# First attention mixer of a two-layer decoder: the position bias added by VectorE in float32 instead of by TensorE in two bfloat16 parts

## Chip, cores and metric

One Trainium2 chip, all 8 cores, one sequence of the batch on each. The metric is device microseconds of the slowest core, from start to end of the program; lower is better. Each core has TensorE (PE, with weight loads as PEld), VectorE (DVE), ScalarE (ACT), GpSimd (POOL) and the DMA queues that SyncE (SPq) and GpSimd (POOLq) issue. Each engine takes its instructions in order and waits on semaphores.

## The reference

Two layers. Each normalizes x, projects it, runs three causal token mixers side by side, merges them by gates, and adds the result and a per-layer embedding. This is the first mixer, with 4 heads of two maps each (S = 2048, head size 64, values 128 wide):

```python
def block(i):                       # 128 queries against all keys up to them
    s = jnp.einsum('bqhmd,bkhmd->bhmqk', qb, kf) * scale
    rel = (q0 + jnp.arange(Q_BLOCK))[:, None] - k_idx[None, :]
    bias = jnp.moveaxis(table[t5_bucket(rel)][..., :DA_HEADS], -1, 0)
    s = jnp.where(rel >= 0, s + bias[None, :, None], NEG)
    pm = jax.nn.softmax(s, axis=-1)
    w = pm[:, :, 0] - lam * pm[:, :, 1]
    return jnp.einsum('bhqk,bkhe->bqhe', w.astype(v.dtype), v)
```

From a distance of 128 on, all keys share one bucket, and a constant does not change a softmax. So only the last 256 keys of a block of queries (its own 128 and the 128 in front) need a bias, taken relative to that constant. The second mixer has 8 heads with no bias, the third 8 heads with a window of 128 and a bias.

## The kernel before

Everything is in one Python program that emits the five engines' instruction lists by hand. After a set-up (constants, normalization and transposes of x, bias tables, first projections) each layer has three stages, and all engines meet at the end of each: attention (all three mixers), gated merge, output and embedding.

**Jobs.** The attention stage is a list of 224 jobs: 64 of the first mixer ("a": 4 heads x 16 blocks of 128 queries), 128 of the second, 32 of the third. The blocks of a head come as 8, 0, 9, 1, ... 15, 7 (`tile_of`). A block i has (i+1)*128 key columns. `pieces` cuts these into pieces of at most 1024 columns, which is two PSUM banks of 512 float32: for the first mixer first both maps of columns 0 to 1023, then both maps of the rest. One piece lies in a pair of banks; there are two pairs.

**TensorE** (`pe_attention`, `scores`) does, for each job in order, the scores of its pieces, then the product of the probabilities with the values of a job that lies 4 jobs back (L849), and between pieces the projections of later heads that `spread` has laid there (L686, L692, L699, L706 and others), in proportion to the pieces' widths. In heads 0 and 1 the scores of both maps are computed together (L793), the two maps in the two pairs, so the next piece waits until both pairs have been read. In heads 2 and 3 each map is a piece of its own (L818), and the pairs alternate. The bias of the last 256 columns is added in PSUM by matmuls with an identity: its table is kept as two bfloat16 parts (high and low), so each bank that holds biased columns gets two matmuls (L805 in heads 0 and 1, L822 in heads 2 and 3). Before the scores TensorE waits until the minima have been taken from that pair.

**VectorE** (`minima`, L1161) moves each piece to SBUF and takes the row minimum with it in one instruction (scores are computed negated, so this is the softmax maximum). The minimum of the second piece starts from that of the first. After the instruction comes a read of the accumulator (DVE_READ_ACCUMULATOR). Between jobs it merges the outputs of two jobs (L1180 to L1187).

**ScalarE** (`probs`, L978) takes the exponential of a whole row, map 0 then map 1, with the last minimum as bias, and moves the projections out of PSUM. **SyncE** then has each map's probabilities transposed by DMA (L1740), and in head 2 also the latent tiles of the second mixer (L1751). **GpSimd** forms the gates from the projections (L1489 to L1505) and issues the weight loads.

**Third mixer.** Its VectorE instruction (L1137, shown by the profile as CUSTOM_DVE_ANT_0) already adds a float32 bias from SBUF as it takes the minimum.

**Bias tables.** In the set-up TensorE reverses the tables with a matmul (L593), VectorE negates them and adds the mask (`read_table`, L1304), ScalarE rounds the first mixer's four to the high part (`first_part`, L1026), and VectorE forms the low part (`second_part`, L1310). The stage's end is a wait of all engines (L577, L578) for each other.

## Time and profile before

| | |
|---|---|
| median of 3 runs | 2515.8 us (2513.25 to 2757.85) |
| the profiled execution | 2515.83 us |
| its span, slowest of 8 cores (core 5) | 2513.9 us |
| spans of the 8 cores | 2493.5 to 2513.9 us |
| busy TensorE, VectorE, ScalarE, GpSimd | 82%, 53%, 53%, 45% of the span |
| mean busy share of 16 DMA engines | 75% (56.1% and 18.5% on two queues) |

Times in the profile are microseconds from the span's start; the time of an execution is 1.9 us above its span. A matmul's duration in a row contains its way through the array, and matmuls overlap; what one costs is read from the start of one to the start of the next. PEclk is the granted TensorE clock as a share of the full 2.4 GHz, averaged over the stretch, and it moves between that and 1.2 GHz.

### The profile page before, as it was taken

What the parts mean: (1) busy time and instruction counts of PE and PEld (TensorE: products, weight loads), DVE (VectorE), ACT (ScalarE), POOL (GpSimd) and SP (SyncE); (2) the same over time, 40 slices, a digit from 0 to 9 for tenths busy, and PEclk for the clock granted to TensorE, in tenths of its full rate; (3) what the DMA queues carried; (4) which work ended last, traced back from release to release, by engine and by line L of the source; (5) the groups of instructions that cost most, each with busy time, mean ns of one, the idle gap of its engine ahead of it and who ended that gap; (6) DMA issues with size and microseconds to landing.
All of it is one profiled execution on the core that took longest, in us unless ns stands there. A gap on an engine that the chain in (4) does not pass through costs nothing.

```text
span 2513.9 us, 50731 instructions; the slowest of 8 cores (2493.5 to 2513.9 us)
## 1 busy us (share of the span) xinstructions
PE 2056.3 (82%) x14842; PEld 1125.2 (45%) x14842; DVE 1333.4 (53%) x3244; ACT 1332.0 (53%) x2690; POOL 1133.0 (45%) x2070
## 2 busy tenths in 40 slices
PE   1688998777779689998778889886777876999897
PEld 0254555444455334443333555553544533444343
DVE  3246666677656722223563566667677464222265
ACT  3356775677767612223444677676777663222243
POOL 3143645643353345544660655364524423555342
PEclk9899998888789689999998999997979876999999
DMA  9849987789979956533965788888999797476144
GB/s 226 127 77 138 143 138 143 115 142 171 160 130 130 182 71 75 64 49 120 189 151 92 115 134 129 145 141 137 157 170 154 116 170 117 43 82 82 55 143 147
DMA packets 970949, 318.51 MB, mean 127 GB/s; under 512 B 925580, under 2 KB 954680, under 8 KB 970296
## 3 DMA queue, kind: packets, MB, share of 16 engines
q1 hardware_dynamic: 828432, 264.52, 56.1%
q0 software_dynamic: 140672, 49.16, 18.5%
q8 instruction: 126, 2.06, 0.4%
q10 hardware_dynamic: 1576, 1.59, 0.3%
q14 instruction: 143, 1.17, 0.2%
HBM read 137.81 MB, written 25.18 MB: 65 GB/s over the span
## 4 chain that ended last, share of the span: by engine, by line
PE 47%; SPq 14%; issue 10%; DMA 9%; DVE 8%; POOL 6%; ACT 5%; POOLq 1%; DVEq 0%; ACTq 0%
PE ps L610 13%; SPq L1740 9%; DMA arena<-arena 8%; PE ps L617 7%; DVE arena L1161 4%; PE ps L686 4%; PE ps L656 3%; PE ps L699 3%; PE ps L629 3%; PE ps L818 2%; PE ps L692 2%; ACT arena L978 2%; PE ps L849 2%; SPq L1853 1%; POOLq L577 1%
## 5 line engine op out<-in xcount | busy, mean ns | idle before, releaser
L1161 DVE TENSOR_SCALAR_CACHE_REDUCE arena<-ps 128x1024 f32<-128x1024 f32 (+7 forms) x512 | 494.7, 987 | 326.3 <-PE ps L825 88.9
L610 PE MATMUL ps<-arena 128*128 128x512 bf16 x1536 | 366.7, 382 | 14.7 <-SPq L577 14.7
L818 PE MATMUL ps<-arena 96*128 96x512 bf16 (+1 forms) x960 | 298.9, 387 | 94.8 <-DVE arena L1161 90.8
L984 ACT ACTIVATE arena<-arena 128x1152 bf16<-128x1152 f32 (+15 forms) x256 | 306.4, 1198 | 127.7 <-DMA arena<-arena 87.5
L978 ACT ACTIVATE arena<-arena 128x1152 bf16<-128x1152 f32 (+15 forms) x256 | 305.7, 1197 | 86.4 <-DVE arena L1161 78.2
L1337 DVE SCALAR_TENSOR_TENSOR arena<-arena,ps 128x512 f32<-128x512 f32 x192 | 132.0, 687 | 386.7 <-ACT arena L1045 383.6
L1045 ACT ACTIVATE arena<-ps 128x512 f32<-128x512 f32 x192 | 114.6, 597 | 416.7 <-PE ps L617 416.7
L1161 DVE TENSOR_SCALAR_CACHE_REDUCE arena<-ps,arena 128x128 f32<-128x128 f32 (+7 forms) x256 | 206.2, 816 | 165.3 <-PE ps L805 63.1
L1489 POOL TENSOR_TENSOR arena<-arena 128x512 f32<-128x512 f32 x96 | 121.8, 1269 | 297.2 <-ACT arena L917 296.8
L699 PE MATMUL ps<-arena 128*128 128x256 bf16 x1536 | 201.0, 289 | 48.0 <-DMA arena<-w_in 23.2
L610 PEld LDWEIGHTS ps<-arena 128*128 128x128 bf16 x1536 | 150.9, 98 | 198.3 <-issue 19.4
L686 PE MATMUL ps<-arena 128*128 128x512 bf16 x832 | 211.1, 403 | 17.3 <-DMA arena<-arena 10.8
L617 PE MATMUL ps<-arena 128*128 128x512 bf16 x768 | 198.2, 381 | 0.0
L699 PEld LDWEIGHTS ps<-arena 128*128 128x128 bf16 x1536 | 155.1, 103 | 84.6 <-issue 56.3
L1683 POOL TENSOR_TENSOR arena<-arena 128x512 f32<-128x512 f32 x64 | 81.6, 1276 | 192.2 <-DVE arena L1337 192.2
L849 PE MATMUL ps<-arena 128*128 128x128 bf16 x2176 | 156.1, 230 | 5.1 <-DVE arena L1187 4.2
L818 PEld LDWEIGHTS ps<-arena 96*128 96x128 bf16 (+1 forms) x960 | 74.1, 101 | 191.4 <-issue 177.4
L849 PEld LDWEIGHTS ps<-arena 128*128 128x128 bf16 x2176 | 144.2, 104 | 10.6 <-issue 6.0
L857 PE MATMUL ps<-arena 128*128 128x64 bf16 x2176 | 117.7, 203 | 23.2 <-DMA arena<-arena 19.8
L969 ACT ACTIVATE arena<-arena 128x256 bf16<-128x256 f32 x256 | 108.1, 497 | 49.7 <-DVE arena L1137 27.0
L686 PEld LDWEIGHTS ps<-arena 128*128 128x128 bf16 x832 | 80.3, 102 | 118.0 <-issue 47.8
L629 PE MATMUL ps<-arena 128*128 128x512 bf16 x512 | 120.4, 391 | 15.3 <-POOLq L577 9.3
(187 smaller groups left out, 3509.6 us busy)
## 6 DMA issues: line engine op xcount, KB each, us to landing
arena<-w_in POOLq DMA_DIRECT2D x68, 256.0 KB, 5.7
arena<-x SPq DMA_DIRECT2D x32, 512.0 KB, 10.7
arena<-arena SPq DMA_TRANSPOSE x716, 3.9
x_scr<-arena SPq DMA_DIRECT2D x16, 512.0 KB, 3.4
arena<-x_scr SPq DMA_DIRECT2D x16, 512.0 KB, 4.3
out<-arena SPq DMA_DIRECT2D x16, 512.0 KB, 3.2
u_scr<-arena SPq DMA_DIRECT2D x14, 512.0 KB, 3.5
arena<-u_scr SPq DMA_DIRECT2D x14, 512.0 KB, 6.9
```

The source lines that it names most:

```text
L610: pe.matmul(PS(pg), WG[wb][:, kc, br, :], hT[:, kc, tb * 512:(tb + 1) * 512], start=kc == 0, stop=kc == 7)
L617: mm = pe.matmul(PS(pg + 1), WB[wb][:, kc, br, :], uT[:, UPLACE[br * 4 + kc], tb * 512:(tb + 1) * 512], start=kc == 0, stop=kc == 3)
L629: mm = pe.matmul(PS(2 * (t % 2) + half), y2[:, kc, t * 128:(t + 1) * 128], wout[:, kc, half * 512:(half + 1) * 512], start=kc == 0, stop=k ...
L686: mm = pe.matmul(PS(b), w[:, kc, :], hT[:, kc, tb * 512:(tb + 1) * 512], start=kc == 0, stop=kc == 7)
L699: mm = pe.matmul(PS(b)[:, t2 * 256:(t2 + 1) * 256], hT[:, kc, t * 128:(t + 1) * 128], Wz[:, kc, :], start=kc == 0, stop=kc == 7)
L818: mm = pe.matmul(ps[:, 0:b - a], q, kr[hd % 2][p0:p0 + K, a:b], start=True, stop=True)
L849: mm = pe.matmul(PS(bank)[:, k * 128:(k + 1) * 128], pt[:, j, :], v_all[hd // 2][:, j, (hd % 2) * 128:(hd % 2 + 1) * 128], start=j == 0, s ...
L978: act.activation(out=PBV(n, m)[:, 0:N], in_=SB[s_slots(n)[m]][:, 0:N], func=AF.Exp, scale=-1.0, bias=mn[:, 4 * (n % 4) + 2 * m + (last // ...
L984: act.activation(out=PB[slot4(n)][:, 0:N], in_=SB[s_slots(n)[0]][:, 0:N], func=AF.Exp, scale=-1.0, bias=mn[:, 4 * (n % 4) + last:4 * (n % ...
L1161: dve.tensor_scalar(out=buf[:, c0:c0 + w], in0=PSP((pair + 2 * p) % 4)[:, 0:w], scalar1=0.0, scalar2=start, op0=ALU.add, op1=ALU.min, accu ...
L1337: dve.scalar_tensor_tensor(out=pr[n % 6], in0=Tsb[n % 2], scalar=1.0, in1=PS(2 * (n % 4) + 1), op0=ALU.add, op1=ALU.mult).then_inc(s_ac.h, ...
L1740: sp.dma_start_transpose(out=PTV(n, m), in_=PBV(n, m)[:, 0:pt_blocks(n) * 128]).then_inc(s_PT[k].h, s_PT[k].mark(l, n, m, by=16))
```

## The change

For the first mixer TensorE computes the scores only. VectorE takes the columns of a piece in up to two instructions: the far columns with the plain minimum as before, and the last 256 with the instruction of the third mixer, which adds the bias in float32 from one table. The new function `reductions` gives them in order: in heads 0 and 1 (`step` 2) the far parts of both maps, then the near parts of both; in heads 2 and 3 far and near of one map, then of the other. Each of them starts from the minimum of the one before on the same map and waits for it. The block with 9 x 128 columns is cut at 896 instead of 1024. In the set-up the identity that reverses the tables is negated, VectorE writes each table with one instruction, and ScalarE's rounding and VectorE's low part are gone. The row of minima has 32 columns instead of 16, and the buffers behind it lie 64 bytes further on.

```diff
@@ pieces
-    return [(m, c0, min(1024, n - c0)) for c0 in range(0, n, 1024) for m in range(2 if st == "a" else 1)]
+    if st == "b":
+        return [(0, c0, min(1024, n - c0)) for c0 in range(0, n, 1024)]
+    first = 896 if n == 1152 else min(n, 1024)
+    return [(m, c0, w) for c0, w in ((0, first), (first, n - first)) if w > 0 for m in range(2)]
+
+
+def reductions(job):
+    st, hd, s = job
+    if st == "b":
+        return [(p, 0, c0, c0 + w, False) for p, (_, c0, w) in enumerate(pieces(job))]
+    near = max(0, (tile_of(st, s) - 1) * 128)
+    out = []
+    ps = pieces(job)
+    step = 2 if hd < 2 else 1
+    for p0 in range(0, len(ps), step):
+        for p in range(p0, p0 + step):
+            m, c0, w = ps[p]
+            if c0 < near:
+                out.append((p, m, c0, min(near, c0 + w), False))
+        for p in range(p0, p0 + step):
+            m, c0, w = ps[p]
+            if c0 + w > near:
+                out.append((p, m, near, c0 + w, True))
+    return out
@@ buffers
-    bA = b16(2, 4, 256)
+    bA = f32(4, 256)
-    mn = f32(16)
+    mn = f32(32)
@@ scores, heads 0 and 1
-                        if half == last and c0 + w <= (i - 1) * 128:
+                        if half == last:
                             mm.then_inc(s_S.h, s_S.mark(l, n, p + mp))
-                if c0 + w > (i - 1) * 128:
-                    for mp in range(2):
-                        for half in range(last + 1):
...
-                                for part in range(2):
-                                    mm = pe.matmul(PS((pair + 2 * mp) % 4 + half)[:, near - a:b - a], ident, bA[:, part, hd, near - (i - 1) * 128:b - (i - 1) * 128],
-                                                   start=False, stop=True, skip_group_check=True)
-                        mm.then_inc(s_S.h, s_S.mark(l, n, p + mp))
@@ scores, heads 2 and 3
-                    if st == "a":
-                        for part in range(2):
-                            mm = pe.matmul(ps[:, near - a:b - a], ident, bA[:, part, hd, near - (i - 1) * 128:b - (i - 1) * 128],
-                                           start=False, stop=True, skip_group_check=True)
@@ minima
-            for p, (m, c0, w) in enumerate(pieces(JOBS[n])):
+            todo = reductions(JOBS[n])
...
+                    start = min_col(n, m, came[m] - 1)
+                    dve.wait_ge(s_T.h, s_T.at(*before[m]))
...
+                if near:
+                    ins = dve.tensor_tensor_reduce(out=out, in0=ps, in1=bA[:, hd, 256 - (b - a):256], scale=1.0, scalar=start,
+                                                   op0=ALU.add, op1=ALU.min, accum_out=min_col(n, m, came[m]))
+                else:
+                    ins = dve.tensor_scalar(out=out, in0=ps, scalar1=0.0, scalar2=start, op0=ALU.add, op1=ALU.min,
+                                            accum_out=min_col(n, m, came[m]))
@@ set-up, ScalarE
-        def first_part(hd):
-            act.wait_ge(s_bc.h, s_bc.at(hd, "read"))
-            act.activation(out=bA[:, 0, hd, :], in_=tb0[hd % 4], func=AF.Identity, bias=cbias[:, hd:hd + 1]).then_inc(s_bh.h, s_bh.mark(hd))
@@ set-up, VectorE
+            if hd < 4:
+                ins = dve.scalar_tensor_tensor(out=bA[:, hd, :], in0=PS(6 + hd % 2)[:, 0:256], scalar=cbias[:, hd:hd + 1], in1=maskAC[:, 0, :],
+                                               op0=ALU.add, op1=ALU.add)
+            else:
+                ins = dve.tensor_tensor(out=bC0[:, hd - 4, :], in0=PS(6 + hd % 2)[:, 0:256], in1=maskAC[:, 1, :], op=ALU.add)
-        def second_part(hd):
...
@@ host_consts
-    J = np.ascontiguousarray(np.eye(128, dtype=np.float32)[::-1])
+    J = np.ascontiguousarray(-np.eye(128, dtype=np.float32)[::-1])
```

How the instructions move is seen in three places. The first is TensorE at the start of head 0, blocks 8 and 0. L793 are scores, L805 the bias matmuls, L692 projections. Before:

```order
L686 MATMUL ps<-arena 128x512 x16
L793 MATMUL ps<-arena 128x512 x4
L805 MATMUL ps<-arena 128x128 x4
L692 MATMUL ps<-arena 128x512 x32
L793 MATMUL ps<-arena 128x128 x2
L805 MATMUL ps<-arena 128x128 x4
```

And of the changed kernel, where L822 are the scores, L715 and L721 the projections:

```order
L715 MATMUL ps<-arena 128x512 x16
L822 MATMUL ps<-arena 128x512 x2
L822 MATMUL ps<-arena 128x384 x2
L721 MATMUL ps<-arena 128x512 x32
L822 MATMUL ps<-arena 128x256 x2
L822 MATMUL ps<-arena 128x128 x2
```

The bias matmuls are gone and the cut of block 8 has moved; the projections stand where they stood.

The second is VectorE in head 0, blocks 12 and 4. L1161 is the minimum, x2 are the two maps. Before:

```order
L1161 TENSOR_SCALAR arena<-ps 128x1024 x2
L1161 TENSOR_SCALAR arena<-ps,arena 128x640 x2
L1161 TENSOR_SCALAR arena<-ps 128x640 x2
L1180 COPY arena<-ps 128x256
L1181 RECIPROCAL arena<-arena 128x2
```

And of the changed kernel, where L1173 is the plain minimum and L1170, an ISA instruction, the one with the bias (its second row, with one column, reads the accumulator):

```order
L1173 TENSOR_SCALAR arena<-ps 128x1024 x2
L1173 TENSOR_SCALAR arena<-ps,arena 128x384 x2
L1170 ISA arena<-ps,arena 128x256
L1170 ISA arena 128x1
L1170 ISA arena<-ps,arena 128x256
L1170 ISA arena 128x1
L1173 TENSOR_SCALAR arena<-ps 128x384 x2
L1170 ISA arena<-ps,arena 128x256
L1170 ISA arena 128x1
L1170 ISA arena<-ps,arena 128x256
L1170 ISA arena 128x1
```

Each reduction that holds biased columns has become a shorter one, with one of 256 columns behind both maps.

The third is VectorE where the maps are pieces of their own, a block of 14 x 128 columns. Before, the second pieces of both maps stand side by side:

```order
L1161 TENSOR_SCALAR arena<-ps 128x1024 x2
L1161 TENSOR_SCALAR arena<-ps,arena 128x768 x2
L1161 TENSOR_SCALAR arena<-ps 128x768 x2
L1180 COPY arena<-ps 128x256
L1181 RECIPROCAL arena<-arena 128x2
```

And of the changed kernel:

```order
L1173 TENSOR_SCALAR arena<-ps 128x1024 x2
L1173 TENSOR_SCALAR arena<-ps,arena 128x512
L1170 ISA arena<-ps,arena 128x256
L1170 ISA arena 128x1
L1173 TENSOR_SCALAR arena<-ps,arena 128x512
L1170 ISA arena<-ps,arena 128x256
L1170 ISA arena 128x1
```

Here the reduction with the bias stands right behind the one whose minimum it takes as its start.

## Rows read from the trace of the kernel before

**Rows 1.** Busy us (instructions) of each engine, granted clock, DMA share, GB/s, by stretch.

```profile
98.00:190.00 92.00, 79.30 (x557) 44.83 (x558) 39.99 (x104) 53.45 (x114) 35.90 (x31) 0.92 0.59 88
190.00:281.00 91.00, 75.95 (x723) 48.84 (x722) 62.83 (x156) 65.75 (x141) 44.56 (x68) 1.00 0.98 148
281.00:372.00 91.00, 89.03 (x743) 49.55 (x743) 58.04 (x151) 69.11 (x216) 40.02 (x73) 1.00 0.85 131
372.00:461.00 89.00, 73.73 (x602) 47.41 (x599) 56.45 (x137) 57.53 (x123) 49.18 (x95) 0.87 0.73 135
...
158.00:170.00 12.00, 11.12 (x111) 8.53 (x109) 6.17 (x12) 6.23 (x19) 10.82 (x10) 1.00 0.43 87
...
386.00:398.00 12.00, 9.94 (x76) 6.96 (x76) 6.03 (x18) 5.05 (x9) 3.14 (x5) 0.64 0.66 106
```

**Rows 2.** TensorE's waits for VectorE, heads 0 to 3: us, times, longest.

```profile
PE ps L793 <- DVE arena L1161: 7.8, 7, 3.1
...
PE ps L793 <- DVE arena L1161: 14.4, 14, 1.8
...
PE ps L818 <- DVE arena L1161: 0.8, 2, 0.5
...
PE ps L818 <- DVE arena L1161: 14.5, 13, 2.4
```

**Rows 3.** The chain of waits from 281 to 372 us, by line.

```profile
by line: SPq L1740 31.6%; SPq L1751 17.4%; issue 11.7%; DMA arena<-arena 10.3%; PE ps L849 5.6%; PE ps L706 4.9%; PE ps L818 3.5%; DVE arena L1161 3.2%; ACT arena L978 2.6%; PE ps L822 2.2%; PE ps L686 1.9%; ACT arena L932 1.6%; SPq L1775 1
```

**Rows 4.** The bias matmuls of heads 0 and 1, line 805: ns min/median/max, first and last start.

```profile
L805 PE MATMUL ps<-arena x304: 219/272/314, 99.5 to 1508.1; 128*128 128x256 bf16 x96, 128*128 128x128 bf16 x56
```

**Rows 5.** Timeline of head 1, a last piece of 768 columns: start, us, engine, line.

```profile
251.67 0.50 PE L793 MATMUL ps<-arena 64*128 64x512 bf16 x4 [0.95 <-DVE arena L1161]
...
252.11 0.61 PE L805 MATMUL ps<-arena 128*128 128x256 bf16 x4
...
252.55 1.50 PE L849 MATMUL ps<-arena 128*128 128x128 bf16 x24
252.69 1.02 DVE L1161 TENSOR_SCALAR_CACHE_REDUCE arena<-ps,arena 128x768 f32<-128x768 f32 x1 [1.17 <-PE ps L805]
...
253.63 0.08 DVE L1161 DVE_READ_ACCUMULATOR arena<-ps,arena 128x1 f32 x1
253.63 1.01 DVE L1161 TENSOR_SCALAR_CACHE_REDUCE arena<-ps,arena 128x768 f32<-128x768 f32 x1
```

**Rows 6.** Timeline of head 0, a first piece, scores without bias.

```profile
125.12 0.61 PE L793 MATMUL ps<-arena 64*128 64x512 bf16 x4
...
125.91 1.23 DVE L1161 TENSOR_SCALAR_CACHE_REDUCE arena<-ps 128x1024 f32<-128x1024 f32 x1 [3.43 <-PE ps L793]
```

**Rows 7.** Timeline of VectorE in the third mixer.

```profile
800.08 0.48 DVE L1137 CUSTOM_DVE_ANT_0 arena<-ps,arena 128x255 f32<-128x255 f32 x1
...
800.49 0.48 DVE L1137 CUSTOM_DVE_ANT_0 arena<-ps,arena 128x255 f32<-128x255 f32 x1
```

**Rows 8.** Groups by shape: the plain reduction; busy us, mean ns, idle before.

```profile
L1161 DVE TENSOR_SCALAR_CACHE_REDUCE arena<-ps 128x1024 f32<-128x1024 f32 x288 | 345.8, 1220 | 131.2 <-PE ps L818 49.7 <-PE ps L793 31.4 <-PE ps L825 19.6
...
L1161 DVE TENSOR_SCALAR_CACHE_REDUCE arena<-ps 128x512 f32<-128x512 f32 x32 | 21.6, 686 | 17.8 <-PE ps L822 5.5 <-PE ps L825 4.6 <-PE ps L805 4.2
```

**Rows 9.** Timeline of VectorE in the second mixer, both pieces of one job.

```profile
499.61 1.22 DVE L1161 TENSOR_SCALAR_CACHE_REDUCE arena<-ps 128x1024 f32<-128x1024 f32 x1
500.76 0.08 DVE L1161 DVE_READ_ACCUMULATOR arena<-ps 128x1 f32 x1
500.96 1.15 DVE L1161 TENSOR_SCALAR_CACHE_REDUCE arena<-ps,arena 128x896 f32<-128x896 f32 x1
```

**Rows 10.** The chain of waits across the end of the set-up.

```profile
73.62 24.55 POOLq L577
```

**Rows 11.** VectorE's low parts of the tables: ns min/median/max, first and last start.

```profile
L1310 DVE SCALAR_TENSOR_TENSOR arena<-arena x4: 476/480/484, 66.1 to 72.4; 128x256 bf16<-128x256 f32 x4
```

**Rows 12.** Timeline of TensorE in head 3.

```profile
386.42 3.62 PE L849 MATMUL ps<-arena 128*128 128x128 bf16 x32
```

69 lines of the change are left out of this document (29 added, 40 removed).

## The prediction

> **What bounds the kernel now.** I read first the busy time by stretch, since the change touches only the first mixer, and its end has to be looked for there. The mixer runs from 98 to 461 us in layer 0 and takes as much in layer 1, some 726 us of the 2513.9. The four stretches of [rows 1] are its four heads in layer 0, 91 us each. In all of them TensorE is the fullest engine (76 to 89 us of 91), VectorE has 40 to 63, ScalarE 53 to 69. The granted TensorE clock is 1.00 in heads 1 and 2, 0.92 and 0.87 in heads 0 and 3.
>
> Then the waits of TensorE by head [rows 2]. It waits for VectorE 7.8 us in head 0, 14.4 in head 1, 0.8 in head 2 and 14.5 in head 3. So most pieces are TensorE's to end: it comes late to the next scores because it does products and projections in order, and VectorE waits for it. About a third are VectorE's: TensorE stands before the scores until the minima have emptied the bank. Last, the chain of waits in head 2: half of it is the DMA queue of SyncE (31.6 and 17.4%) [rows 3], which hands out the transposes one behind the other.
>
> **Part 1, TensorE loses the bias matmuls.** There are 304 in heads 0 and 1 over both layers [rows 4], and as many in heads 2 and 3, which have the same blocks: 76 in each head of each layer. Their mean of 0.27 us is latency, so the cost is taken from starts. In heads 0 and 1 a job has four of 128x256: the first starts at 252.11, the next other matmul at 252.55 [rows 5], so 0.44 us. Jobs whose last 256 columns straddle a bank have eight of 128x128, taken as the same 0.44, the one-block job four, at half. A head has 15 such jobs at 0.44 and one at 0.22: 6.8 us, times 8 is 54.6 us at the full clock. In heads 2 and 3 the same work falls as 0.22 per map.
>
> **Part 2, VectorE starts earlier.** In [rows 5] the scores of a 768-column piece start at 251.67 and the minimum at 252.69, 1.02 us later. Where there are scores alone it starts 0.18 us behind the end of their row (125.12 plus 0.61, then 125.91) [rows 6]. By that it would have started at 251.67 + 0.50 + 0.18 = 252.35, that is 0.34 us earlier. For heads 2 and 3, with half the bias matmuls per map, I take 0.22.
>
> **Part 3, VectorE gets more to do.** In 12 of 16 jobs, for each map, one reduction becomes two: the far columns as before, the last 256 with the fused add and minimum. A 255-column fused one of the third mixer starts 0.41 us behind the one in front of it, at 800.49 behind 800.08 [rows 7]. The 256 columns that the plain reduction no longer covers are worth (1220 - 686)/512 = 1.04 ns each [rows 8], 0.27 us. So a split costs 0.41 - 0.27 = 0.14 us. In heads 2 and 3 the near reduction stands right behind the far one and waits for its minimum. The second mixer has that wait today: a plain reduction starts 0.20 us behind the start of the accumulator read on which it waits (500.76, 500.96) [rows 9], where one that doesn't wait starts with it (253.63, 253.63) [rows 5]. In heads 0 and 1 the other map's reduction lies between and covers it. So 0.14 us there and 0.34 in heads 2 and 3: 2 layers x 2 heads x 12 jobs x 2 maps = 96 splits each, 13.4 + 32.6 = 46 us. The jobs of one and two blocks have a fused reduction in place of the plain one, 32 in all. A plain one needs 0.08 us and 1.04 ns a column from start to start (1.15 for 1024, 499.61 to 500.76) [rows 9], 0.35 for 256 against 0.41: 0.06 each, 2 us. Jobs of nine and ten blocks keep their number. VectorE: +48 us in all. Its bounds: nothing (all in today's idle time) to 48. The Trainium skill has a rule on this wait: "VectorE: DVE Perf Modes", section "The DRAIN you can't avoid", says that a semaphore between VectorE instructions costs nothing extra, as the drain is there anyway. By that rule alone VectorE would gain 29 us instead of 48; [rows 9] doesn't agree for a wait on an accumulator, by 0.20 us each, and I go by the row.
>
> **Part 4, ScalarE's first exponential comes later in heads 0 and 1.** Map 0's minimum is ready today after one reduction, and ScalarE takes the exponential of map 0 while VectorE does map 1. Now it is ready after far 0, far 1 and near 0. With w the columns of the last piece that is later by the far reduction of map 1 (0.08 + 1.04 x (w - 256)/1000) and 0.14, less the 0.34 of part 2. Over w = 384 to 1024 the mean is 0.55 + 0.14 - 0.34 = 0.35 us; map 1's is ready 0.06 us earlier. Two exponentials in a row start 0.35 us later: 48 jobs, 17 us if each is paid. ScalarE has 20 to 40% idle time in [rows 1], so I take a quarter, 4 us, inside the terms below.
>
> **Part 5, the set-up.** Four VectorE instructions of 0.48 us go, and four ScalarE ones, and the first head's tables are ready sooner. The stage's end waits for GpSimd's queue: 24.55 us of the chain from 73.62 on [rows 10], and the last of these four starts at 72.4 [rows 11]. Cover 25 us, gain 0. The first job of a head is cut at 896 instead of 1024 columns: 896 plus 256 against 1024 plus 128, the same sum. All later buffers move by 64 bytes; no row prices that, I take 0 (either side within a us or two).
>
> **The sum, by head and layer.** A piece that TensorE ends gains the matmuls (0.44, or 0.22 per map); one that VectorE ends gains the earlier start less the split: 0.34 - 0.28 = 0.06 in heads 0 and 1, 0.22 - 0.34 = -0.12 per map in heads 2 and 3.
> - Head 0: 7 waits for VectorE, so some 10 jobs at 0.44 = 4.4. But GpSimd's gate products fill it from 158 to 182 us (10.8 of 12 us in the first half of that) [rows 1]. I take 3.
> - Head 1: 14 of 24 pieces are VectorE's; some 8 last pieces at 0.44 and the rest at 0.06: 4, less ScalarE's 1: 3.
> - Head 2: all at 0.44, 6.8 us. The queue's transposes are half of layer 0's chain and are not shortened. I take 4.5 as a mean of both layers.
> - Head 3: 13 waits, about 10 on last pieces: -1.2; 22 at 0.22: +4.8. VectorE has less slack left after that (57 + 9 of 89 us). I take 2.5.
>
> That is 13 us a layer, 26 us, from which I take 4 for stretches in which TensorE now idles longer and runs at the low clock. **Forecast: 22 us less.** The profiled execution took 2515.83 us (span 2513.9 and 1.9 around it), the median is 2515.8: the same, so 2494 us.
>
> **Rival 1: the clock takes it back.** From 386 to 398 us, in head 3, the granted clock is 0.64 [rows 1], a mixture of the levels of 1.2 and 2.4 GHz. There 32 products of 128x128 took 3.62 us [rows 12], 113 ns each, while 24 took 1.50 in head 1 [rows 5], 63 ns each: 1.6 us lost in one group. Less work on TensorE and longer waits for VectorE make such stretches likelier. Two more such groups in each of 8 heads cost 2 x 1.6 x 8 = 26 us, all that the sum above gives: 2516 us. For: heads 0 and 3 are already at 0.92 and 0.87. Against: head 1 waits 14.4 us and stays at 1.00. The Trainium skill, "TensorE: Matmul & The Clock Gate", section "Part 1: The HAM clock gate", states the rule that the throttled clock is the default state and activity releases it; it speaks against any change that only thins out TensorE.
>
> **Rival 2, slower: VectorE and ScalarE carry the first mixer.** One mechanism: the minimum arrives later and the exponential behind it, and TensorE's cut falls into time in which it waits for these anyway. Price: 17 us (part 4 in full) and 0.12 x 96 = 12 us for heads 2 and 3: 2515.8 + 29 = 2545 us. It decides from the point where TensorE waits for VectorE or ScalarE in nearly all pieces instead of a third. For: VectorE ends a third now, and gets 48 us. Against: in head 2 TensorE has 89.0 of 91 us and waits 0.8.
>
> **Rival 3, faster: TensorE bounds all of it.** All 54.6 us, at the mean clock of some 0.95: 57 us, 2459 us. For: the 1.00 clock with 89 of 91 us in head 2. Against: [rows 2], head 1 and 3.
>
> **How the numbers follow.** Forecast 0.52, rival 1 0.20, rival 2 0.17, rival 3 0.11. Eight in ten need the forecast with its own spread (2478 to 2508), rival 1 and half of each outer case: 2467 to 2533. Faster by over 2% means under 2465.5: about half of rival 3 and nothing else, 0.07. Slower by over 2% is over 2566, beyond even rival 2: 0.02. 2% is about what a measurement of this kernel can tell from no change. Within: 0.91.
>
> **What would show it.** TensorE's busy time less by some 60 to 90 us in the page's sum of latencies, and no bias matmuls; VectorE's more by about 50 us or over (its row counts overlapping reads); a fused 128x256 at 0.48 us; starts 0.20 us behind the read in heads 2 and 3. Heads 0 to 3 shorter by 3, 3, 4.5 and 2.5 us each; the second and third mixers, the merge and the output stage as long as before. Waits of TensorE for VectorE above 60 us instead of 37.5 in layer 0's mixer, with granted clocks under 0.85 in heads 1 and 2, mean rival 1 or 2; a fused instruction over 0.6 us, or a head longer than now, makes the forecast wrong.

## The result and the profile after

The changed kernel takes 2505.33 us (median of 8 executions, 2498.31 to 2697.58) against 2515.62 for the kernel before on the same chip: a ratio of 0.9955, with a 95% interval of 0.9935 to 0.9974; it compares the executions that were not disturbed. On 2514 us that is 11 us less (7 to 16 by the interval), half of the 22 that were forecast. It lies in the forecast's range, and within the 2% that count as no change. The profiled execution took 2502.1 us, its span is 2500.5 (core 2).

The page of the changed kernel, busy time of each engine:

```profile
PE 2020.2 (81%) x14234; PEld 1087.1 (43%) x14234; DVE 1362.3 (54%) x3624; ACT 1325.8 (53%) x2686; POOL 1136.6 (45%) x2070
```

The page of before has 14842 matmuls in 2056.3 us of TensorE, and 1333.4 us of VectorE. So the 608 bias matmuls are gone, with 36 us of busy time (60 to 90 were forecast; the rest of the rows got longer, since the clock below is lower), and VectorE has 29 us more where 50 or over were forecast. Its busy time counts two overlapping instructions once and holds none of the waits on the accumulator, so it shows only a part of what the split costs.

The four stretches of [rows 1] are not quite the heads: by the table below the heads of the kernel before are 101, 77, 91 and 85 us long, not 91 each. So both kernels are cut here into stretches as long as their heads: busy us (instructions) of PE, PEld, DVE, ACT and POOL, clock, DMA share, GB/s. (TensorE's first scores of heads 1, 2 and 3 stand at 205.0, 280.4 and 372.4 us before and at 197.6, 271.6 and 360.7 after, up to 8 us behind these bounds.) The kernel before:

```profile
98.00:200.00 102.00, 89.30 (x634) 50.02 (x635) 46.49 (x119) 59.18 (x130) 37.45 (x35) 0.93 0.67 93
200.00:277.00 77.00, 62.63 (x619) 41.65 (x617) 54.22 (x139) 56.02 (x119) 39.36 (x61) 1.00 0.95 151
277.00:368.00 91.00, 88.35 (x725) 48.65 (x723) 58.87 (x152) 69.46 (x212) 43.29 (x75) 1.00 0.84 129
368.00:454.00 86.00, 70.91 (x583) 45.66 (x580) 54.12 (x134) 55.00 (x122) 43.80 (x90) 0.86 0.76 141
```

The changed kernel:

```profile
94.00:190.00 96.00, 80.81 (x532) 42.25 (x529) 48.26 (x154) 58.34 (x129) 35.90 (x31) 0.92 0.63 97
190.00:267.00 77.00, 59.56 (x566) 36.97 (x565) 58.45 (x187) 55.46 (x119) 39.12 (x63) 0.98 0.99 151
267.00:354.00 87.00, 78.85 (x603) 40.96 (x602) 61.10 (x201) 67.02 (x210) 43.20 (x76) 0.96 0.84 130
354.00:440.00 86.00, 68.79 (x569) 43.72 (x567) 59.35 (x185) 57.42 (x127) 46.52 (x93) 0.80 0.89 149
```

VectorE and TensorE are now about equally full in head 1 (58 and 60 of 77 us, where they had 54 and 63), and the granted clock has fallen in every head: by 0.01 in head 0, to 0.98 and 0.96 in heads 1 and 2 where it was 1.00, to 0.80 in head 3 where it was 0.86. TensorE's waits for VectorE in these stretches of the kernel before are 7.8, 14.4, 1.5 and 14.5 us, so the reading of [rows 2] by head stands.

TensorE's matmul groups from 98 to 440 us, idle time and its releasers at the row's end, which answer to [rows 2]. L836 are the scores of heads 2 and 3, L822 those of heads 0 and 1:

```profile
L836 PE MATMUL ps<-arena 64*128 64x512 bf16 (+3 forms) x156 | 43.5, 386 | 21.4 <-DVE arena L1173 16.4 <-DVE arena L1170 4.6
...
L822 PE MATMUL ps<-arena 64*128 64x512 bf16 (+3 forms) x156 | 23.1, 356 | 26.7 <-DVE arena L1173 13.3 <-DVE arena L1170 13.0
```

TensorE waits 47.3 us for VectorE (16.4 + 4.6 + 13.3 + 13.0), where the same stretch of before gives 37.6 (and the whole mixer 37.5 by [rows 2]): 10 us more in one layer.

Three pieces of VectorE's timeline show the new instructions. First head 1, where far and near parts of both maps alternate:

```profile
254.40 0.89 DVE L1173 TENSOR_SCALAR_CACHE_REDUCE arena<-ps,arena 128x640 f32<-128x640 f32 x1 [0.88 <-PE ps L822]
...
255.21 0.88 DVE L1173 TENSOR_SCALAR_CACHE_REDUCE arena<-ps,arena 128x640 f32<-128x640 f32 x1
...
256.01 0.48 DVE L1170 CUSTOM_DVE_ANT_0 arena<-ps,arena 128x256 f32<-128x256 f32 x1
...
256.42 0.48 DVE L1170 CUSTOM_DVE_ANT_0 arena<-ps,arena 128x256 f32<-128x256 f32 x1
256.82 0.08 DVE L1170 DVE_READ_ACCUMULATOR2_ANT arena<- 128x1 f32 x1
```

A fused one starts 0.41 us after the one in front and takes 0.48, both as forecast from [rows 7]. VectorE's idle time ahead of the last piece is 0.88 us; in [rows 5] it was 1.17. Next head 3, where the near part stands right behind its far part:

```profile
423.45 0.88 DVE L1173 TENSOR_SCALAR_CACHE_REDUCE arena<-ps,arena 128x640 f32<-128x640 f32 x1
424.25 0.08 DVE L1173 DVE_READ_ACCUMULATOR arena<-ps,arena 128x1 f32 x1
424.48 0.48 DVE L1170 CUSTOM_DVE_ANT_0 arena<-ps,arena 128x256 f32<-128x256 f32 x1
```

The start at 424.48 lies 0.23 us behind that of the accumulator read (0.20 forecast from [rows 9]; in head 1 it is 0.00).

For the time of a head the eight cores' traces were taken: from the start of its first exponential to that of the next head's, the median of the cores, in us, for each layer. The last column is the shortest and longest core of the changed kernel. This table is worked out, it is no view of the profile; its sizes are good to about 1 us in heads 0 to 2 and 2 us in head 3 and the second mixer, as e7 and e9 below, which repeat one kernel or the other, show.

| stage | before | after | change | forecast | cores, after |
|---|---|---|---|---|---|
| head 0, layers 0 and 1 | 100.6, 100.4 | 97.7, 98.1 | -2.9, -2.3 | -3 | 97.3-100.1, 97.2-99.9 |
| head 1 | 76.7, 76.9 | 76.4, 76.5 | -0.3, -0.4 | -3 | 76.3-78.1, 75.1-79.2 |
| head 2 | 90.9, 90.9 | 87.4, 89.6 | -3.5, -1.3 | -4.5 | 87.0-88.2, 88.3-90.2 |
| head 3 | 85.4, 85.2 | 83.6, 84.1 | -1.8, -1.1 | -2.5 | 83.5-85.6, 81.2-85.3 |
| second mixer | 322.2, 320.8 | 326.5, 322.5 | +4.3, +1.7 | 0 | 323.3-329.8, 319.1-326.4 |

The eight heads together went from 707.0 to 693.4 us, 13.6 less, where the forecast had 26. The missing part lies mostly in head 1 (5.3 of it) and in head 2 of layer 1 (3.2). The second mixer took 6.0 us more and the rest of the program 5.5 less; both are about what repeats of one kernel differ by, and that they cancel is chance.

### The profile page after: what moved, and what is told of

It reads as the page before. It is cut to its first block, busy times and chain, and to the rows that moved or that the text cites. A ratio compares the mean times of both kernels' runs of the same rounds, so it can differ in the third digit from the quotient of the medians.

```text
span 2500.5 us, 50263 instructions; the slowest of 8 cores (2484.3 to 2500.5 us)
## 1 busy us (share of the span) xinstructions
PE 2020.2 (81%) x14234; PEld 1087.1 (43%) x14234; DVE 1362.3 (54%) x3624; ACT 1325.8 (53%) x2686; POOL 1136.6 (45%) x2070
## 4 chain that ended last, share of the span: by engine, by line
PE 47%; issue 12%; DVE 10%; SPq 10%; DMA 9%; POOL 6%; ACT 4%; POOLq 1%; DVEq 1%; ACTq 0%
PE ps L639 13%; DMA arena<-arena 8%; SPq L1751 7%; PE ps L646 7%; DVE arena L1173 4%; PE ps L715 4%; PE ps L685 4%; PE ps L728 3%; PE ps L658 3%; PE ps L836 3%; PE ps L862 2%; PE ps L721 2%; POOL arena L1500 1%; POOLq L606 1%; DVE arena L1140 1%
## 5 line engine op out<-in xcount | busy, mean ns | idle before, releaser
L1173 DVE TENSOR_SCALAR_CACHE_REDUCE arena<-ps 128x1024 f32<-128x1024 f32 (+1 forms) x480 | 457.0, 972 | 260.1 <-PE ps L836 97.1
L836 PE MATMUL ps<-arena 96*128 96x512 bf16 (+1 forms) x960 | 306.8, 406 | 104.6 <-DVE arena L1173 90.1
L639 PE MATMUL ps<-arena 128*128 128x512 bf16 x1536 | 365.9, 381 | 14.6 <-SPq L606 14.6
L997 ACT ACTIVATE arena<-arena 128x1152 bf16<-128x1152 f32 (+15 forms) x256 | 306.2, 1197 | 132.8 <-DMA arena<-arena 88.6
L1173 DVE TENSOR_SCALAR_CACHE_REDUCE arena<-ps,arena 128x128 f32<-128x128 f32 (+2 forms) x224 | 168.3, 759 | 125.7 <-PE ps L838 61.0
L639 PEld LDWEIGHTS ps<-arena 128*128 128x128 bf16 x1536 | 150.8, 98 | 197.5 <-issue 18.2
L715 PE MATMUL ps<-arena 128*128 128x512 bf16 x832 | 218.3, 413 | 20.8 <-DMA arena<-arena 11.8
L646 PE MATMUL ps<-arena 128*128 128x512 bf16 x768 | 197.3, 379 | 0.0
L728 PEld LDWEIGHTS ps<-arena 128*128 128x128 bf16 x1536 | 151.1, 102 | 90.3 <-issue 64.5
L862 PE MATMUL ps<-arena 128*128 128x128 bf16 x2176 | 163.0, 236 | 12.0 <-DMA arena<-arena 6.9
L836 PEld LDWEIGHTS ps<-arena 96*128 96x128 bf16 (+1 forms) x960 | 72.6, 103 | 205.4 <-issue 194.4
L862 PEld LDWEIGHTS ps<-arena 128*128 128x128 bf16 x2176 | 141.6, 106 | 45.3 <-issue 41.1
L1170 DVE CUSTOM_DVE_ANT_0 arena<-ps,arena 128x256 f32<-128x256 f32 (+1 forms) x256 | 114.2, 466 | 70.3 <-PE ps L822 28.6
L870 PE MATMUL ps<-arena 128*128 128x64 bf16 x2176 | 123.3, 207 | 24.2 <-DMA arena<-arena 20.9
L715 PEld LDWEIGHTS ps<-arena 128*128 128x128 bf16 x832 | 81.0, 104 | 131.2 <-issue 64.3
L982 ACT ACTIVATE arena<-arena 128x256 bf16<-128x256 f32 x256 | 108.5, 497 | 51.1 <-DMA arena<-arena 26.6
```

The lines of the kernel that those rows point to most:

```text
L639: pe.matmul(PS(pg), WG[wb][:, kc, br, :], hT[:, kc, tb * 512:(tb + 1) * 512], start=kc == 0, stop=kc == 7)
L646: mm = pe.matmul(PS(pg + 1), WB[wb][:, kc, br, :], uT[:, UPLACE[br * 4 + kc], tb * 512:(tb + 1) * 512], start=kc == 0, stop=kc == 3)
L715: mm = pe.matmul(PS(b), w[:, kc, :], hT[:, kc, tb * 512:(tb + 1) * 512], start=kc == 0, stop=kc == 7)
L728: mm = pe.matmul(PS(b)[:, t2 * 256:(t2 + 1) * 256], hT[:, kc, t * 128:(t + 1) * 128], Wz[:, kc, :], start=kc == 0, stop=kc == 7)
L836: mm = pe.matmul(ps[:, 0:b - a], q, kr[hd % 2][p0:p0 + K, a:b], start=True, stop=True)
L862: mm = pe.matmul(PS(bank)[:, k * 128:(k + 1) * 128], pt[:, j, :], v_all[hd // 2][:, j, (hd % 2) * 128:(hd % 2 + 1) * 128], start=j == 0, s ...
```

## The experiments

Two theories stood at the start. A: TensorE's cut is worth more than the total shows, and the split of VectorE's reductions takes the rest back. B: the low clock takes it back (the prediction's rival 1). Ratios below are against the kernel before, run on the same chip; microseconds are (ratio - 1) x 2514. The sum over heads is that of the table above, 707.0 us for the kernel before and 693.4 for the changed one. The waits are of the slowest core; the stretch holds the whole mixer in the faster kernels and ends some us before it in the slower ones.

| run | ratio (95%) | us | eight heads, us | TensorE's wait for VectorE, 98 to 440 us |
|---|---|---|---|---|
| changed kernel | 0.9955 (0.9935 to 0.9974) | -11 | 693.4 | 47.3 |
| e1_pe_alone | 0.9900 (0.9881 to 0.9919) | -25 | 675.1 | 36.0 |
| e2_split_alone | 1.0075 (1.0059 to 1.0091) | +19 | 728.0 | 42.7 |
| e3_map_by_map | 1.0022 (1.0005 to 1.0040) | +6 | 708.1 | 52.8 |
| e4_filler | 1.0004 (0.9991 to 1.0018) | +1 | 708.5 | 38.5 |
| e5_both_far_first | 0.9964 (0.9952 to 0.9976) | -9 | 695.8 | 47.4 |
| e6_no_split | 0.9889 (0.9872 to 0.9906) | -28 | 673.8 | 36.7 |
| e7_shift | 0.9997 (0.9984 to 1.0010) | -1 | | |
| e8_zero_table | 0.9934 (0.9918 to 0.9950) | -17 | 684.3 | 39.5 |
| e9_change_again | 0.9959 (0.9945 to 0.9973) | -10 | 692.1 | |
| e10_large_unsplit | 0.9896 (0.9881 to 0.9912) | -26 | 682.8 | 43.8 |
| e11_zeros_in_front | 0.9936 (0.9916 to 0.9955) | -16 | 681.8 | |
| e12_next_table | 0.9934 (0.9909 to 0.9959) | -17 | 683.8 | 41.8 |

**e1_pe_alone: the kernel before without the bias matmuls of the first mixer** (the bias and the causal mask are left out of it).

```diff
-                        if half == last and c0 + w <= (i - 1) * 128:
+                        if half == last:
                             mm.then_inc(s_S.h, s_S.mark(l, n, p + mp))
-                if c0 + w > (i - 1) * 128:
...
-                    if st == "a":
-                        for part in range(2):
-                            mm = pe.matmul(ps[:, near - a:b - a], ident, bA[:, part, hd, near - (i - 1) * 128:b - (i - 1) * 128],
-                                           start=False, stop=True, skip_group_check=True)
-                    else:
+                    if st == "b":
```

> The kernel before without the first mixer's bias matmuls, and nothing on VectorE changed, so the bias and the causal mask of the first mixer are left out. Theory A (VectorE's splits and ScalarE's later start ate the gain): with them gone the whole gain shows, 35 to 50 us less than before, heads 1 and 3 shorter by 4 us or more each, and the granted clock hardly moves. Theory B (the low clock ate it): the gain stays at 10 to 25 us, and the granted clock falls in heads 0 to 3 as in the changed kernel, to under 0.98 in heads 1 and 2 and under 0.82 in head 3.

25 us less: under A's 35, at the top of B's 10 to 25. The cut is worth 25 us, and not 54.6, with VectorE's work as it was. The windows of its layer 0:

```profile
94.00:190.00 96.00, 78.23 (x528) 41.28 (x529) 43.71 (x115) 58.10 (x129) 35.90 (x31) 0.94 0.61 95
190.00:267.00 77.00, 61.44 (x569) 37.83 (x568) 55.42 (x141) 56.38 (x121) 39.38 (x64) 0.96 1.01 157
267.00:354.00 87.00, 76.92 (x637) 41.68 (x635) 56.34 (x152) 68.59 (x211) 44.18 (x76) 1.00 0.77 126
354.00:440.00 86.00, 67.13 (x535) 42.21 (x533) 52.67 (x135) 56.26 (x127) 46.49 (x93) 0.78 0.93 150
```

The clock has fallen here as in the changed kernel (averaged over the cores 0.93, 0.99, 0.97 and 0.80 in the four heads, against 0.93, 0.98, 0.97 and 0.78), with no split in it. So TensorE's thinner work lowers it, and a kernel with this clock can still be 14 us faster than the changed one. So each theory has a half right: the heads are A's, the clock is B's. By head it gained 2.9 and 4.9 us in head 0, 4.7 in head 1 in both layers, 0.8 and 2.2 in head 2, 6.0 and 5.7 in head 3: the heads 1 and 3, in which the prediction counted the most waits for VectorE, gain the most.

Where the rest of the 54.6 us went is seen in part. Over both layers TensorE waits 26.6 us for ScalarE in the first mixer (it stands before a projection until its PSUM bank is emptied), against 11.2 in the kernel before, and 57.0 us for VectorE against 59.6 (medians of the eight cores). In head 2 the chain of waits, which answers to [rows 3], is SyncE's queue as it was before:

```profile
by line: SPq L1725 32.2%; SPq L1736 23.0%; DMA arena<-arena 10.0%; issue 8.9%; PE ps L834 6.5%; PE ps L686 6.2%; PE ps L807 3.1%; SPq L1760 2.4%; PE ps L706 1.6%; POOL arena L1477 1.5%; POOL arena L1480 1.5%; DVE arena L1146 1.2%; SPq L1766
```

L1725 and L1736 are the transposes, 55% of the chain, where [rows 3] has 49. [Rows 3] is one core, though: on cores 1 and 3 of the same execution TensorE's lines are 84 and 78% of that chain, and head 2 takes the same 91 us. Before, the two chains were about as long as each other; the change shortens one of them.

**e2_split_alone: the kernel before with `reductions`, both parts plain, bias matmuls kept.**

```diff
+            todo = reductions(JOBS[n])
...
+                ins = dve.tensor_scalar(out=out, in0=ps, scalar1=0.0, scalar2=start, op0=ALU.add, op1=ALU.min,
+                                        accum_out=min_col(n, m, came[m]))
```

> The kernel before with VectorE's reductions cut into far and near (both plain), TensorE's bias matmuls kept. Same result as before. Theory A: slower than before by 15 to 30 us, of the 46 us of new VectorE time. Theory B: slower by under 8 us, in time in which VectorE waited for TensorE anyway; the granted clock as before (1.00 in heads 1 and 2) or lower by under 0.01.

19 us more, where the second instruction and the waits add up to 46 by the prediction. Two fifths of the split's time is paid while TensorE still has the bias matmuls, and the two parts alone give -25 + 19 = -6 us, near the -11 measured together. A holds so far.

**e3_map_by_map: the changed kernel with the order of heads 2 and 3 in heads 0 and 1 too,** so that each near part waits on its own far part. Nothing else differs.

```diff
-    step = 2 if hd < 2 else 1
+    step = 1
```

> The changed kernel with far and near of one map together in heads 0 and 1 too. Map 0's minimum is then ready some 0.5 us earlier, for 0.20 us of wait on VectorE in each of 96 places. If ScalarE's later start costs (theory A, its ScalarE half), heads 0 and 1 get 1 to 3 us shorter each; if it costs nothing, they get longer by 0 to 3 us each (up to 12 us in all for 19 us of new waits).

Head 1 of layer 0, VectorE: the same 0.22 us between the start of the read and that of the fused one.

```profile
247.34 0.62 DVE L1173 TENSOR_SCALAR_CACHE_REDUCE arena<-ps,arena 128x384 f32<-128x384 f32 x1 [0.77 <-PE ps L822]
247.89 0.08 DVE L1173 DVE_READ_ACCUMULATOR arena<-ps,arena 128x1 f32 x1
248.11 0.48 DVE L1170 CUSTOM_DVE_ANT_0 arena<-ps,arena 128x256 f32<-128x256 f32 x1
248.52 0.08 DVE L1170 DVE_READ_ACCUMULATOR2_ANT arena<- 128x1 f32 x1
248.52 0.61 DVE L1173 TENSOR_SCALAR_CACHE_REDUCE arena<-ps,arena 128x384 f32<-128x384 f32 x1
```

There are 96 such places more (192 in the trace, where the changed kernel has 96), 96 x 0.20 = 19 us, or 22 with the 0.22 to 0.23 that the trace shows. The time rose by 17 (0.9955 to 1.0022; the intervals leave 10 to 24), and heads 0 and 1 by 2.8 and 3.4 us in layer 0 and by 2.5 and 5.1 in layer 1: 13.8 us by the table's measure. So some 6 to 9 tenths of what VectorE loses here are paid, by the table half of it in head 0 and 6 to 9 tenths in head 1. ScalarE has the first map's minimum earlier in this order, and the heads got longer all the same. What this may have given back is inside the few us of the wait that aren't paid, so part 4 of the prediction (4 us) isn't excluded, but it isn't where the time goes.

**e4_filler: the changed kernel with TensorE kept busier.** The first product of a block is computed four times more into the same place, and then written over by the true one.

```diff
+                    for extra in range(4):
+                        pe.matmul(PS(bank)[:, k * 128:(k + 1) * 128], pt[:, 0, :],
+                                  v_all[hd // 2][:, 0, (hd % 2) * 128:(hd % 2 + 1) * 128], start=True, stop=True)
```

> The changed kernel, with four copies of the first product matmul (128x128) of each map in front of each product of the first mixer: about the TensorE work that the change took out, 0.45 us a job, but off the way from the scores to VectorE. The result is the same. Theory B: the granted clock comes back to 0.98 or more in heads 1 and 2 and over 0.84 in head 3, and the time stays within 5 us of the changed kernel's or gets shorter. Theory A: the clock doesn't matter, and where TensorE ends the pieces the filler costs 10 to 25 us.

The clock came back: averaged over the cores 0.97, 0.99, 0.99 and 0.86 in layer 0, against 0.93, 0.98, 0.97 and 0.78 in the changed kernel and 0.95, 1.00, 1.00 and 0.88 before. The kernel got 12 us slower, back to where the kernel before stands. So the work that holds the clock up costs at least what the clock gives. This run doesn't price the clock by itself, since it adds work; e1 and e6, with the low clock and 25 and 28 us less, say that the clock isn't what ate the gain. A bound on it comes from the traces: in the two first mixers TensorE is busy at the lower level for 56 us in the kernel before, 103 in the changed one, 92 in e1 and 93 in e6 (medians of the cores). A product takes 113 ns in a stretch with a low clock ([rows 12]) and 63 in one without. If work at the lower level takes twice as long and all of it lay on the path, the lower clock would be worth at most (103 - 56)/2 = 23 us in the changed kernel and 18 in e1, and at most 5 of the 17 us between the changed kernel and e6. B falls as the cause of what the changed kernel lacks against e1 and e6; what the clock costs in all three is not shown.

**e5_both_far_first: the order of heads 0 and 1 in heads 2 and 3 too,** `step = 2`.

> The changed kernel with its order of heads 0 and 1 (far parts of both maps, then the near parts of both) in heads 2 and 3 as well, so that no near reduction stands right behind the far one whose minimum it starts from. Theory A (the waits on the accumulator are what the split costs, as e3_map_by_map showed for heads 0 and 1, where 96 of them were worth some 17 us): heads 2 and 3 get shorter by 3 to 5 us each per layer, 10 to 18 us less in all, so 0.993 to 0.996 against the changed kernel, some 2490 us, about 0.989 to 0.992 against the kernel before. Theory B (in heads 2 and 3 each map's scores are a piece of their own and TensorE lays projections between them, so the near reduction of map 0 now waits behind the scores of map 1, and the pair of banks comes free later): TensorE's wait for VectorE grows by 0.2 us or more a job, heads 2 and 3 get no shorter or up to 5 us longer each, the ratio against the kernel before 0.996 to 1.003.

No gain: 0.9964 against 0.9955, and heads 2 and 3 at 88.7 and 85.3 us in layer 0 and 88.6 and 85.2 in layer 1, within 2 us of the changed kernel's. Head 3 of layer 0:

```profile
429.00 0.08 DVE L1173 DVE_READ_ACCUMULATOR arena<-ps,arena 128x1 f32 x1
429.93 0.88 DVE L1173 TENSOR_SCALAR_CACHE_REDUCE arena<-ps,arena 128x640 f32<-128x640 f32 x1 [0.85 <-PE ps L836]
430.74 0.08 DVE L1173 DVE_READ_ACCUMULATOR arena<-ps,arena 128x1 f32 x1
430.74 0.48 DVE L1170 CUSTOM_DVE_ANT_0 arena<-ps,arena 128x256 f32<-128x256 f32 x1
```

The wait on the accumulator is gone (the near part starts with the read, at 430.74), but the near part of the first map now stands behind the second map's scores, for which VectorE waits 0.85 us here, as the run's theory B had it. That TensorE would wait longer for VectorE, as B also had it, didn't come (47.4 against 47.3 us). In heads 2 and 3 the order gave no cover.

**e6_no_split: each biased piece in one fused instruction,** the table replaced by stand-in numbers.

```diff
+    return [(p, m, c0, c0 + w, c0 + w > near) for p, (m, c0, w) in enumerate(pieces(job))]
...
-                    ins = dve.tensor_tensor_reduce(out=out, in0=ps, in1=bA[:, hd, 256 - (b - a):256], scale=1.0, scalar=start,
+                    ins = dve.tensor_tensor_reduce(out=out, in0=ps, in1=vf32(0, 8192)[:, 1024 * hd:1024 * hd + b - a], scale=1.0, scalar=start,
```

> Timing only: the changed kernel with each piece of the first mixer taken by one reduction (plain if no column of it has a bias, fused if any has), so nothing is split; the fused one reads stand-in numbers as its bias table, so bias and mask of the first mixer are wrong. Theory A (the split alone eats most of TensorE's gain, 19 us of 25 as e2_split_alone and e1_pe_alone have it): the time comes to that of e1_pe_alone, 2485 to 2495 us, ratio against the kernel before 0.988 to 0.992. Rival (it is the fused instruction itself, slower per column or late to begin, that costs, not the second instruction and the wait behind it): the time stays near the changed kernel's, 2500 to 2510 us, ratio 0.994 or above, and the fused row of 1024 columns takes clearly over the plain one's 1.22 us.

28 us less, the same as e1 within the intervals. Its rows by shape:

```profile
L1162 DVE TENSOR_SCALAR_CACHE_REDUCE arena<-ps 128x1024 f32<-128x1024 f32 x256 | 308.0, 1221 | 117.9 <-PE ps L825 60.9 <-PE ps L811 33.6 <-ACT arena L986 11.1
...
L1159 DVE CUSTOM_DVE_ANT_0 arena<-ps,arena 128x1024 f32<-128x1024 f32 x32 | 39.5, 1253 | 33.6 <-PE ps L825 20.3 <-PE ps L811 13.3
```

The fused row's 1253 ns is the mean of two kinds, which the timeline of head 3 shows apart:

```profile
440.18 1.28 DVE L1159 CUSTOM_DVE_ANT_0 arena<-ps,arena 128x1024 f32<-128x1024 f32 x1 [3.98 <-PE ps L825]
...
442.60 1.23 DVE L1159 CUSTOM_DVE_ANT_0 arena<-ps,arena 128x1024 f32<-128x1024 f32 x1 [1.13 <-PE ps L825]
```

The first starts from an earlier minimum, the second does not. The plain one has the same two sizes, 1220 ns without an earlier minimum [rows 8] and 1283 with one, here in the kernel before:

```profile
L1161 DVE TENSOR_SCALAR_CACHE_REDUCE arena<-ps,arena 128x1024 f32<-128x1024 f32 x32 | 40.8, 1283 | 22.7 <-PE ps L825 8.6 <-PE ps L822 6.9 <-PE ps L805 6.4
```

So adding the bias costs nothing, and the 0.06 us is the price of starting from an earlier minimum. The prediction charged it to the fused instruction also in the jobs of one and two blocks (2 us), where it isn't paid.

The heads stand at 71.9 and 72.1 us in head 1, and 79.7 and 79.2 in head 3, 4 to 5 less than in the changed kernel in each of the four, while head 0 is 1.0 and 2.3 shorter and head 2 no shorter on the mean. So the split costs the changed kernel 17 us (0.9955 to 0.9889), nearly all of it in heads 1 and 3. TensorE's waits tell the same: over both first mixers it waits 73.8 us for VectorE in the changed kernel and 59.9 in e6 (medians of the cores). In head 1 e6 has this loop:

```profile
238.31 0.88 DVE L1159 CUSTOM_DVE_ANT_0 arena<-ps,arena 128x640 f32<-128x640 f32 x1
239.12 0.08 DVE L1159 DVE_READ_ACCUMULATOR2_ANT arena<- 128x1 f32 x1
239.99 0.82 DVE L1159 CUSTOM_DVE_ANT_0 arena<-ps,arena 128x640 f32<-128x640 f32 x1 [0.79 <-PE ps L811]
240.74 0.08 DVE L1159 DVE_READ_ACCUMULATOR2_ANT arena<- 128x1 f32 x1
```

The last reduction of a pair frees the bank, TensorE computes the next scores, and 0.79 us later VectorE starts on them. VectorE and the scores take turns; TensorE's products and projections fill its side of it. What is added to VectorE's side of this loop delays the next scores, unless TensorE is late with other work. In head 1 it is paid in full: 4.5 and 4.4 us against 12 x 2 x 0.14 = 3.4, equal within the table's 1 us.

**e7_shift: the kernel before with the buffers moved by the same 64 bytes** (`mn` with 32 columns). It is there because of the 4.3 and 1.7 us of the second mixer.

> The kernel before with nothing changed but the 64 bytes by which the buffers behind the row of minima are moved. The second mixer took 4 and 2 us longer in the changed kernel and in others that hold no edit there. Theory A (that is spread between profiles, or the lower clock that the first mixer leaves behind): ratio to the kernel before 0.999 to 1.001, second mixer's stages within 2 us of the kernel before's 322 and 321. Rival (the shift changes where transfers and engines meet in SBUF): 3 to 6 us longer in all, ratio 1.001 to 1.0025, and the second mixer 3 us longer in both layers.

Ratio 0.9997, the second mixer at 320.5 and 320.8 us. The move costs nothing.

**e8_zero_table: two thirds of the splits taken away.** Two heads' tables with 512 columns of zeros between them fit where four tables were; the others come back from DRAM by SyncE's queue. Pieces of up to 768 columns take one fused instruction.

```diff
+    from_ = lambda c0, w: c0 if w <= 768 else near
...
+        k = w // 128
+        o, step = (128 * (k - 1), -128) if hd % 2 == 0 else (128 * (8 - k), 128)
+        t = bA[:, o:o + 128]
+        return AP(t.tensor, t.offset, [list(t.ap[0]), [step, k], [1, 128]])
```

> A version of the changed kernel built on what e6_no_split showed, with the whole computation kept: the four kilobytes of the bias tables hold two heads' tables of 256 columns with 512 columns of zeros between them, so that a piece with a bias of up to 768 columns is taken by one fused instruction, and the table of the next head but one is brought back from DRAM by SyncE's queue once a head is done. 64 of the 96 splits per layer go, those of the 896 and 1024 column pieces stay. Theory A (the split costs by the number of instructions): two thirds of what e6_no_split gained on the changed kernel, 10 to 14 us, 2490 to 2496 us and a ratio against the kernel before of 0.990 to 0.993, heads 1 and 3 shorter than in the changed kernel by 2 to 3.5 us each. Rival (the two waits of the large pieces, which hold a pair of banks the longest, are what counts, or the reload and its wait at a head's start cost): no more than 4 us less than the changed kernel, ratio 0.994 or above.

17 us less than the kernel before (0.9934), where the changed kernel on the same chip has 0.9959 (e9, next): 6 us less than it, between theory (10 to 14) and rival (up to 4), with intervals that touch. By the table heads 1 and 3 are shorter by 0.4 and 1.5 us in layer 0 and by 3.0 and 1.5 in layer 1. On the slowest core no engine waits for the reloaded tables, so their landing isn't what the gain lacks.

**e9_change_again: the changed kernel beside it.**

> The changed kernel itself once more, beside the others on the same chip, as their measure. Theory A (what was measured holds on another chip): ratio against the kernel before 0.9935 to 0.9975, the second mixer some 4 us longer in layer 0 than before's 322 and 1 to 3 in layer 1. Rival (the second mixer's part was chance of one profile): its stages within 1 us of 322 and 321.

0.9959: the repeat gives the change 10 us less than the kernel before, where the first had 11. The second mixer took 324.2 and 320.6 us in it, +2.0 and -0.2 against before, so half or more of its +4.3 and +1.7 was the spread of one profile; in layer 0 the run lies between theory and rival.

**e10_large_unsplit: only the third of the splits taken away that e8 kept,** in the pieces of 896 and 1024 columns (stand-in table as in e6): `from_` with `w > 768`.

> Timing only: the counterpart of e8_zero_table. The changed kernel with one fused reduction for the biased pieces of 896 and 1024 columns (4 of the 12 split jobs of a head) and the split kept in those of 384 to 768; the fused instruction reads stand-in numbers as its table, so bias and mask of the first mixer are wrong. e8_zero_table took away the other two thirds of the splits and gained 6 us on the changed kernel, e6_no_split all of them and gained 17. Theory A (the large pieces carry the price, since they come last in the order of a head and hold the banks longest): 9 to 12 us less than the changed kernel, ratio against the kernel before 0.991 to 0.993. Rival (all splits cost alike, and e8 fell short by its reload or by the spread of measurements): 4 to 7 us less, ratio 0.993 to 0.9945.

26 us less than the kernel before and 15 less than the changed one, more than the 9 to 12 of theory A and nearly all that e6 gives, with a third of the splits gone. By the time of whole executions the large pieces carry the price. By the eight heads of the profiled executions it is shared: e10 has 10.6 us less than the changed kernel, e8 9.1, together as much as e6's 19.6. Either way a split in the large pieces, the last four jobs of a head, costs at least twice as much as in the others on the mean. It does not add up head by head, though: in head 1 of layer 0 e8 has 76.0 us and e10 76.2, against 76.4 in the changed kernel and 71.9 in e6. There each part of the splits gives nothing by itself, and both together 4.5. Why that is so, and why the large pieces weigh more, isn't shown.

**e11_zeros_in_front and e12_next_table: no split at all, with the true tables.** The 4 KB hold 768 columns of zeros and one table behind them. In e11 SyncE's queue brings the next table in when a head's last minimum is taken; in e12 it is fetched ahead to a free kilobyte and VectorE copies it over.

```diff
+            if n in (2, 18, 46) or (l, n) == (0, 63):
...
+                sp.dma_start(out=bnext if n < 63 else bA[:, 768:1024], in_=ba_d.ap()[:, 256 * (n // 16):256 * (n // 16) + 256]
+                             ).then_inc(s_bal.h, s_bal.mark(l + n // 63, hd, by=16))
```

> A version with the whole computation kept and no split at all: the four kilobytes of the bias tables hold one table of 256 columns behind 768 columns of zeros, each biased piece is taken by one fused instruction, and SyncE's queue brings the next head's table back from DRAM as soon as the last minimum of a head is taken (7 times in all). Theory A (e10_large_unsplit and e6_no_split carry over, and the reload is covered by the plain reductions at a head's start): 13 to 17 us less than the changed kernel, ratio against the kernel before 0.988 to 0.991, the wait for the table under 0.5 us at each of the 7 places. Rival (the reload lands late and VectorE and TensorE stand at each head's start, or the transposes behind it on SyncE's queue come later): 2 to 4 us at each of the 7 places, 14 to 28 us, which takes all of it: ratio 0.995 or above.

> e11_zeros_in_front with the reload off the path: in it the new table was waited for 25 us in 6 places. Here the next head's table is fetched a head ahead into a free kilobyte (that of two latent tiles), and VectorE copies it behind the zeros when a head's last minimum is taken; the whole computation is kept and nothing is split. Theory A (the wait for the table hid the gain of the unsplit reductions): the time of e6_no_split, a ratio against the kernel before of 0.986 to 0.990, 12 to 20 us less than e11_zeros_in_front, and heads 0 and 2 at 96 to 97 and 88 to 90 us. Rival (the wait fell into time in which TensorE worked off other things, and the gain is bounded elsewhere): within 5 us of e11_zeros_in_front, ratio 0.992 or above.

Both are at 0.993 and not at e6's 0.989, so the rival of each run is nearer than its theory. For e11 the lines of the reload, and who waited for it, say why:

```profile
L1773 SPq DMA_DIRECT2D arena<-ba_scr x7: 509/1093/1365, 206.8 to 1588.6; - x7
...
  DVE arena L1163: 25.0, 6
```

VectorE stands 4.2 us at each of six head starts. Heads 1 and 3 have e6's gain (72.4, 70.5, 79.2 and 77.3 us), heads 0 and 2 give 2 to 4 us of it back. In e12 the wait is left at two places only, head 3's table in both layers, 8.8 us together. SyncE's queue ahead of the first of these:

```profile
356.22 3.17 SPq L1757 DMA_TRANSPOSE arena<-arena  x2
359.49 2.42 SPq L1768 DMA_TRANSPOSE arena<-arena  x2
362.06 0.45 SPq L1790 DMA_DIRECT2D arena<-ba_scr  x1
```

and VectorE's copy:

```profile
365.22 0.32 DVE L1261 COPY arena<-arena 128x256 f32<-128x256 f32 x1 [4.27 <-DMA arena<-ba_scr]
```

The load stands in the queue behind the transposes of head 2 (the ones that [rows 3] shows as half of the chain), and starts at 362.06, 1.1 us after VectorE stood ready for it (365.22 - 4.27 = 360.95). Head 2 is 91.8 and 92.2 us for it, 3 longer than in e6. The total didn't fall from e11 to e12, though 16 us of waits went; e12's executions are also spread more widely than the others' (interval 0.9909 to 0.9959), so what those waits were worth is open. Both, and e8, beat the changed kernel by about 5 us (by 6 us its repeat), with intervals that overlap its own. A later place for head 3's fetch, or another queue, wasn't tried.

## Why the forecast missed by half

**What held.** The direction and the mechanism: TensorE's cut is real, the split takes much of it back, and the prices of the single instructions came out as read from before: 0.41 us from start to start of a fused instruction, an earlier start of about 0.3 (1.17 against 0.88 us, 0.34 forecast), 0.23 where 0.20 was forecast for the wait. In e6 the accumulator of a fused reduction of 896 columns is read 1.07 us after its start, so a pair takes 2.14:

```profile
423.20 1.15 DVE L1159 CUSTOM_DVE_ANT_0 arena<-ps,arena 128x896 f32<-128x896 f32 x1
424.27 0.08 DVE L1159 DVE_READ_ACCUMULATOR2_ANT arena<- 128x1 f32 x1
```

In the changed kernel the same pair takes 254.40 to 256.82, 2.42. That is 0.14 for each split, as forecast. Heads 0 and 3 came out within 1.5 us of their terms, the set-up gave nothing beyond the spread of profiles, and the second and third mixers' instructions are as they were.

**Where it failed: the sum, head 1.** The prediction let 14 of 24 pieces be ended by VectorE, by the count of TensorE's waits in [rows 2], and gave 8 last pieces to TensorE at the full 0.44. Its own price for a piece that VectorE ends was 0.06 us. Head 1 gained 0.3 and 0.4 us in 16 jobs; that price at every job would be 1.0, and 0.44 at 8 of them 3.5. So the term that failed is the 3.5: head 1 shows no sign of pieces that keep the full cut. e1 and e6 show its two sides. The cut alone is worth 4.7 us in head 1, and the split takes 4.5 and 4.4 of it back, which is the price of all its splits and not only of those in the pieces that wait. e3 points the same way, less sharply: a pure delay of VectorE in heads 0 and 1 is paid by 6 to 9 tenths, where the waits are 7 and 14 in 24 pieces. My reading, which no run isolates: a wait is seen at TensorE only if TensorE reaches the scores early. Where it has products and projections to fill the time, it arrives just in time and no wait is seen, and yet its next scores are released by VectorE. Then the count of waits is a lower bound on the share of pieces that an engine ends.

**Head 2 and head 3.** Head 2 had 4.5 a layer and gave 3.5 and 1.3, and e1 shows that even without any split it gives 0.8 and 2.2. TensorE's 89 of 91 us there were not the only limit: the chain through SyncE's queue was about as long, and it is still 55% transposes in e1. Head 3 had 2.5 and gave 1.8 and 1.1; the terms for it were of the right size, but they were the difference of two large ones: the cut alone is worth 6.0 and 5.7 (e1), and the split takes 4 to 5 back (e6).

**The second mixer** took +4.3 and +1.7 us in the first profile and +2.0 and -0.2 in the second. That part of the result is mostly spread between profiles, and e7 excludes the moved buffers.

**Rival 1, the clock.** Its sign was right: the granted clock fell in all heads, by 0.02 to 0.10, and in e1 without a split as well. Its price, 26 us, would have left nothing of the gain; e1 gains 25 with the same fall. In the words of the Trainium skill, "TensorE: Matmul & The Clock Gate", section "Part 1: The HAM clock gate", the low clock is the default that activity releases; the traces agree, down to e4, in which more matmuls brought 0.78 back to 0.86 in head 3. But e4 lost 12 us over it. A low average is therefore no sign of a loss by itself. What the low clock does cost, up to the bound given at e4, stays open, and so does the term of 4 us that the sum had for it.

**Rival 2, VectorE carries the mixer.** It was nearer than its chance of 0.17 says: true of head 1, not of head 2. Its test, a wait of TensorE for VectorE above 60 us in layer 0, wasn't reached (47.3). For its half on ScalarE e3 shows no sign, and ScalarE waits 38 us for VectorE before its exponentials in the changed kernel (98 to 440 us) and 39 in the kernel before (98 to 461 us). **Rival 3** had all of TensorE's 54.6 us; even e1 gives 25.

**The wait on the accumulator.** The rule of the Trainium skill that was weighed, "VectorE: DVE Perf Modes", section "The DRAIN you can't avoid", would make the wait free; the Trainium skill measured it on plain copies. For a wait on an accumulator the traces don't agree: 0.20 us in the kernel before, 0.22 to 0.23 in the changed one and in e3, where 96 more of them come with 17 us.

## What to carry to other kernels

When work moves from one engine to another that shares a buffer with it, look for the loop that the two run in (free bank, refill, start) and price each turn of it; busy shares and the count of waits told too little here, and an engine with filler work may show no wait. A delay of 0.2 us put into the suspected engine at every turn measures directly what share of it is paid (e3). And an instruction cut in two costs its start and its wait, here 0.14 and 0.2 us, even when no column is handled twice: padding a table with zeros, so that one instruction covers the whole piece, takes both back, but the versions that reloaded the table kept only 5 to 6 of the 17 us that this is worth.

## What the runs showed that was not expected

- The granted clock falls when TensorE loses work, even when the kernel gets faster: e1 has 0.78 in head 3 where before had 0.86, and is 25 us shorter.
- The fused add and minimum costs what the plain one costs: 1.23 us for 1024 columns where it starts from nothing, 1.28 where it starts from an earlier minimum (plain: 1220 and 1283 ns).
- With the bias matmuls gone TensorE waits 15 us longer for ScalarE, in e1 and in e6 (26.6 and 26.2 us in both first mixers, 11.2 before): part of the cut only moves the wait.
- Splits cost very unequally: by the time of whole executions a third of them, in the largest pieces, was worth nearly as much as all (e10, 0.9896, against e6, 0.9889), by the heads' times about half; the other two thirds 6 us (e8) and half.
- A 128 KB load from DRAM by SyncE's queue took 2.9 to 5.4 us to land at a head's start (e11), and VectorE stood 4.2 us for it each time.
